# Softmax sums of four score tiles from 32 columns of ones each, in the four quarters of a bank, added up by a float32 matmul

**Profiler page.** One profiled execution on the slowest core, in us unless ns is written; L12 is line 12 of the kernel. 1 busy time (PEld: TensorE's weight loads), 2 busy tenths in 40 slices (PEclk: granted clock), 3 DMA queues, 4 the chain that ended last, 5 costly groups with the idle time before them and its releaser, 6 DMA issues.

```text
span 1816.3 us, 23417 instructions; the slowest of 8 cores (1807.1 to 1816.3 us)
## 1 busy us (share of the span) xinstructions
PE 1703.8 (94%) x8648; PEld 828.0 (46%) x8648; DVE 642.8 (35%) x1110; ACT 415.6 (23%) x684; POOL 110.7 (6%) x213
## 2 busy tenths in 40 slices
PE   4799999999996699999999999899999999999993
PEld 1344555555554455555554544344444444444441
DVE  0163112121220166566666623242122121213377
ACT  0110000000001155666555522321111111010021
POOL 3000000000001000000000010000101110100000
PEclk9999999999998799999999999999999999999997
DMA  9955433333319935667656263343665654442752
GB/s 162 170 109 101 102 87 70 74 75 70 79 39 191 173 68 118 128 134 146 145 97 131 37 100 60 58 65 64 100 102 93 109 85 75 81 77 41 191 185 93
DMA packets 73773, 185.54 MB, mean 102 GB/s; under 512 B 9152, under 2 KB 38208, under 8 KB 67392
## 3 DMA queue, kind: packets, MB, share of 16 engines
q0 software_dynamic: 30096, 110.18, 37.7%
q1 hardware_dynamic: 43568, 73.87, 14.6%
HBM read 268.76 MB, written 25.43 MB: 162 GB/s over the span
## 4 chain that ended last, share of the span: by engine, by line
PE 88%; DMA 6%; DVE 2%; issue 2%; ACT 1%; POOL 0%; another core or an unknown queue 0%; DVEq 0%; ACTq 0%; POOLq 0%
PE ps L499 36%; PE ps L529 9%; PE ps L686 9%; PE ps L536 9%; PE ps L696 5%; PE ps L582 4%; PE ps L566 3%; PE ps L589 3%; PE ps L475 3%; PE ps L483 3%; DMA R_MG<-wBvg 3%; PE ps L465 2%; DMA R_P<-wmv 1%; DMA R_P<-wA 1%; DMA R_P<-wmk 1%
## 5 line engine op out<-in xcount | busy, mean ns | idle before, releaser
L499 PE MATMUL ps<-R_XT,R_P 128*128 128x512 bf16 x3072 | 683.3, 380 | 15.5 <-ACT R_P L807 7.9
L499 PEld LDWEIGHTS ps<-R_XT,R_P 128*128 128x128 bf16 x3072 | 297.9, 98 | 373.7 <-issue 28.4
L789 ACT ACTIVATE R_P<-ps 128x512 bf16<-128x512 f32 (+1 forms) x320 | 173.1, 554 | 42.8 <-PE ps L566 27.7
L686 PE MATMUL ps<-R_Y,R_P 128*128 128x512 bf16 x768 | 168.4, 379 | 0.8 <-DVE R_Y L1106 0.8
L529 PE MATMUL ps<-R_P,R_Y 128*128 128x384 bf16 x1024 | 167.7, 326 | 0.0
L536 PE MATMUL ps<-R_MG,R_P 128*128 128x512 bf16 x768 | 167.3, 379 | 0.0
L829 ACT ACTIVATE R_P<-ps 128x512 f32<-128x512 f32 x96 | 57.3, 597 | 419.2 <-PE ps L499 419.1
L1033 DVE TENSOR_TENSOR R_P<-R_P 128x512 bf16<-128x512 bf16 (+2 forms) x336 | 121.6, 374 | 70.9 <-ACT R_P L789 65.3
L1128 DVE TENSOR_TENSOR R_P<-ps,R_P 128x512 f32<-128x512 f32 x32 | 22.1, 692 | 320.0 <-PE ps L686 320.0
L529 PEld LDWEIGHTS ps<-R_P,R_Y 128*128 128x128 bf16 x1024 | 100.2, 98 | 67.1
L566 PE MATMUL ps<-R_P,R_MG 128*128 128x512 bf16 (+3 forms) x432 | 116.0, 311 | 2.3 <-DVE R_P L1059 2.1
(11 more groups left out here) (114 smaller groups left out, 1185.7 us busy)
## 6 DMA issues: line engine op xcount, KB each, us to landing
R_P<-wA POOLq DMA_DIRECT2D x96, 512.0 KB, 5.6
R_P<-xc POOLq DMA_DIRECT2D x8, 1536.0 KB, 13.8
R_P<-wbr POOLq DMA_DIRECT2D x48, 256.0 KB, 5.2
R_MG<-kT_scr SPq DMA_DIRECT2D x8, 1024.0 KB, 21.1
R_MG<-v_scr SPq DMA_DIRECT2D x8, 1024.0 KB, 23.2
R_Y<-xown SPq DMA_DIRECT2D x8, 1024.0 KB, 11.2
out<-R_Y SPq DMA_DIRECT2D x16, 512.0 KB, 2.6
kT_scr<-R_P SPq DMA_DIRECT2D x8, 768.0 KB, 3.8
```

Source lines behind the costliest of these rows:

```text
L499: i = h.matmul(PS[bank_of[0]][:, :], lhsT=ws[sl][:, kc, :], rhs=xT[:, kc, half * 512:(half + 1) * 512], start=kc == 0, stop=kc == 15)
L686: i = h.matmul(PS[b][:, :], lhsT=wbr_sb[fc % 2][br][:, kc, :], rhs=Y[:, br * 8 + kc, half * 512:(half + 1) * 512], start=kc == 0, stop=kc ...
L789: h.activation(out=pT[k % 8][:, 0:w], in_=PS[banks.of("s", hd, ui)][:, 0:w], func=AF.Exp, scale=SCALE_A).then_inc(act_exp.handle, act_exp. ...
```

**Starting point.**

| | before |
|---|---|
| time, median of 3 runs | 1818.77 us (1817.23 to 1819.1) |
| the profiled execution: time | 1817.87 us |
| its span, slowest core | 1816.3 us (cores 1807.1 to 1816.3) |
| TensorE busy | 1703.8 us, 94% |
| VectorE busy | 642.8 us, 35% |
| ScalarE busy | 415.6 us, 23% |
| TensorE's share of the chain that ended last | 88% |
| ones matmuls of the masked units, L589, busy | 109.7 us, 368 of them |
| value matmuls, L582, busy | 115.9 us, 432 of them |
| score matmuls, L566, busy | 116.0 us, 432 of them |
| exponentials, L789, busy | 173.1 us, 320 of them |

**Task.**

```python
s_sel = jnp.einsum('bhqd,bhqrkd->bhqrk', qc, k_sel) * scale
s_own = jnp.einsum('bhqd,bhkd->bhqk', qc, k_own) * scale
logits = jnp.concatenate([s_sel.reshape(...), s_own], axis=-1)   # masked with -inf
p = jax.nn.softmax(logits.astype(jnp.float32), axis=-1).astype(v.dtype)
y_a = (p_sel @ v_sel + p_own @ v_own) * jax.nn.silu(z_a)
```

**Change tried.** The ones matmuls of four units in a row now stand together after the value matmul of the fourth. Each has 32 columns of ones and writes one quarter of the partitions of bank `2 + half`, so that the bank collects four partial sums. After the last unit VectorE copies both banks to SBUF (`dsb`), and one float32 matmul a half with a matrix of 1/32 adds the four quarters into a bank out of the rotation, from which the reciprocal reads. The semaphore that frees `pT` buffers counts fours of units instead of units, and the diagonal unit of the first half goes first, so that every part of the first group starts its quarter.

```diff
--- before.py
+++ after.py
@@ -87,8 +88,9 @@
         units += [(half, g + 1, [((g + 1, r), a + 128, h1)]) for r in (1, 2, 3)] + [(half, g + 1, [((g + 1, 0), a + 256, h1)])]
         units += [(half, g + 2, [((g + 2, 1), a + 256, h1), ((g + 2, 0), a + 384, h1)]),
                   (half, g + 2, [((g + 2, 2), a + 256, h1), ((g + 2, 3), a + 256, h1)]),
-                  (half, g + 3, [((g + 3, r), a + 384, h1) for r in (1, 2, 3)]),
-                  (half, None, [((g + i, 0), a + 128 * i, a + 128 * i + 128) for i in range(4)])]
+                  (half, g + 3, [((g + 3, r), a + 384, h1) for r in (1, 2, 3)])]
+        diagonal = (half, None, [((g + i, 0), a + 128 * i, a + 128 * i + 128) for i in range(4)])
+        units.insert(0 if half == 0 else len(units), diagonal)
     return units
 
 
@@ -155,6 +157,7 @@
         addc = sbt("addc_s", [128, 8, 16], F32)
         kms = sbt("kms", [128, 8, 32], F32)
         kmt = sbt("kmt", [128, 8, 16], F32)
+        quart = sbt("quart", [128, 128], F32)
         kmb = sbt("kmb", [128, 8, 16], BF16)
         wcb = sbt("wcb", [128, 8, 128], BF16)
         rden = sbt("rden", [128, 512], F32)
@@ -204,6 +207,7 @@
         top8 = P(49, 64, F32).rearrange("p (t e) -> p t e", t=8)
         selb, selT = P(49.25, 128), P(49.5, 128)
         mtmp = P(50, 512, F32)
+        dsb = [P(52 + 2 * i, 512, F32) for i in range(2)]
         qT = [P(56 + 2 * i, 1024) for i in range(2)]
         kt_sb = [R_MG[:, i * 4096:(i + 1) * 4096] for i in range(2)]
         vh_sb = [R_MG[:, 8192 + i * 4096:8192 + (i + 1) * 4096].rearrange("p (n d) -> p n d", n=32) for i in range(2)]
@@ -328,7 +332,7 @@
                 stream(("qc", 2 * c), ("qc", 2 * c + 1), ("zc", 2 * c), ("zc", 2 * c + 1))
                 if c == 1:
                     e.wait_ge(dve_fin, 7, 1, "y")
-                    e.wait_ge(pe_att, "pv", 7, NU - 1)
+                    e.wait_ge(pe_att, "pv", 7, NU // 4 - 1)
                     load_wbr(0)
                     load_wbr(1)
             stream(("g0", 0), ("g1", 0), ("g2", 0))
@@ -413,7 +417,7 @@
                 store_sel(h, e, hd)
                 for g in range(8):
                     load_mask(hd, g)
-                e.wait_ge(pe_att, "pv", hd - 1, NU - 1)
+                e.wait_ge(pe_att, "pv", hd - 1, NU // 4 - 1)
                 if hd + 1 < 8:
                     load_kt(hd + 1)
                     load_vh(hd + 1)
@@ -572,23 +576,41 @@
                 e.wait_ge(l_vh[hd % 2], hd)
                 if ui == FIRST[half]:
                     banks.take(e, (half,), ("o", hd, half), (dve_fin, hd, half, "o"))
-                    banks.take(e, (2 + half,), ("d", hd, half), (dve_fin, hd, half, "r"))
+                    banks.take(e, (2 + half,), ("d", hd, half), (dve_fin, hd, half, "d"))
                 e.wait_ge(dve_msk, hd, ui)
                 first, last = ui == FIRST[half], ui == LAST[half]
                 p, base = pT[(hd * NU + ui) % 8], 512 * half
                 c = 0
                 for n, ((kg, r), x0, x1) in enumerate(parts):
                     end = last and n == len(parts) - 1
-                    h.matmul(PS[half][:, x0 - base:x1 - base], lhsT=vh_sb[hd % 2][:, k_pos(kg, r), :], rhs=p[:, c:c + x1 - x0], start=first, stop=end)
+                    h.matmul(PS[half][:, x0 - base:x1 - base], lhsT=vh_sb[hd % 2][:, k_pos(kg, r), :], rhs=p[:, c:c + x1 - x0], start=first and n == 0, stop=end)
                     c += x1 - x0
-                if g is None:
-                    i = h.matmul(PS[2 + half][:, :], lhsT=onesb[:], rhs=p, start=first, stop=last)
-                else:
-                    c = 0
-                    for (kg, r), x0, x1 in parts:
-                        i = h.matmul(PS[2 + half][:, x0 - base:x1 - base], lhsT=onesb[:], rhs=p[:, c:c + x1 - x0], start=first, stop=False)
-                        c += x1 - x0
-                i.then_inc(pe_att.handle, pe_att.up("pv", hd, ui))
+                if ui % 4 == 3:
+                    sums(hd, ui // 4)
+
+            def sums(hd, four):
+
+                half = UNITS[4 * four][0]
+                first, last, base = 4 * four == FIRST[half], 4 * four + 3 == LAST[half], 512 * half
+                for n in range(4):
+                    for j in range(4):
+                        _, g, parts = UNITS[4 * four + j]
+                        if g is None and n == 0:
+                            x0, x1, c = base, base + 512, 0
+                        elif g is not None and n < len(parts):
+                            x0, x1, c = parts[n][1], parts[n][2], sum(b - a for _, a, b in parts[:n])
+                        else:
+                            continue
+                        p = pT[(hd * NU + 4 * four + j) % 8]
+                        i = h.matmul(PS[2 + half][32 * j:32 * j + 32, x0 - base:x1 - base], lhsT=onesb[:, 0:32], rhs=p[:, c:c + x1 - x0], start=first and n == 0, stop=last and (g is None or n == len(parts) - 1))
+                i.then_inc(pe_att.handle, pe_att.up("pv", hd, four))
+
+            def quarters(hd):
+
+                for half in range(2):
+                    e.wait_ge(dve_fin, hd, half, "d")
+                    b = banks.take(e, SCORES, ("den", hd, half), (dve_fin, hd, half, "r"))
+                    h.matmul(PS[b][:, :], lhsT=quart[:], rhs=dsb[half], start=True, stop=True).then_inc(pe_att.handle, pe_att.up("den", hd, half))
 
             def mix(g):
                 for hb in range(2):
@@ -615,6 +637,7 @@
                 if more:
                     block_scores(SCORES, hd + 1)
                 proj(SCORES, "zg", hd, 1)
+                quarters(hd)
                 if more:
                     proj(SCORES, "z", hd + 1, 0)
                     transpose_sel(SCORES, hd + 1)
@@ -784,7 +807,7 @@
                     w = sum(x1 - x0 for _, x0, x1 in parts)
                     k = hd * NU + ui
                     if k >= 8:
-                        e.wait_ge(pe_att, "pv", (k - 8) // NU, (k - 8) % NU)
+                        e.wait_ge(pe_att, "pv", (k - 8) // NU, (k - 8) % NU // 4)
                     e.wait_ge(pe_att, "s", hd, ui)
                     h.activation(out=pT[k % 8][:, 0:w], in_=PS[banks.of("s", hd, ui)][:, 0:w], func=AF.Exp, scale=SCALE_A).then_inc(
                         act_exp.handle, act_exp.up(hd, ui))
@@ -873,6 +896,7 @@
 
         def dve_program(h):
             e = Engine(h)
+            h.memset(quart[:], 1.0 / 32.0).then_inc(dve_c.handle, dve_c.up("quart"))
             h.memset(onesb[:], 1.0).then_inc(dve_c.handle, dve_c.up("ones"))
             e.wait_ge(l_past)
             h.tensor_scalar(out=pm1[:], in0=past_s[:], scalar1=-1.0, scalar2=BIGM, op0=ALU.add, op1=ALU.mult).then_inc(dve_c.handle, dve_c.up("pm1"))
@@ -1032,14 +1056,21 @@
                     end = c == sum(b - a for _, a, b in parts)
                     h.tensor_tensor(out=v, in0=v, in1=m, op=ALU.mult).then_inc(dve_msk.handle, dve_msk.up(hd, ui) if end else dve_msk.up(hd, ui, n))
 
+            def take_sums(hd):
+                for half in range(2):
+                    e.wait_ge(pe_att, "pv", hd, LAST[half] // 4)
+                    if hd >= 1:
+                        e.wait_ge(pe_att, "den", hd - 1, half)
+                    h.tensor_copy(out=dsb[half], in_=PS[2 + half][:, :]).then_inc(dve_fin.handle, dve_fin.up(hd, half, "d"))
+
             def finish(hd, half):
                 cs = slice(half * 512, half * 512 + 512)
-                e.wait_ge(pe_att, "pv", hd, LAST[half])
+                e.wait_ge(pe_att, "den", hd, half)
                 if half == 1:
                     e.wait_ge(dve_fin, hd, 0, "y")
                 elif hd >= 1:
                     e.wait_ge(dve_fin, hd - 1, 1, "y")
-                h.reciprocal(out=rden[:], in_=PS[2 + half][:, :]).then_inc(dve_fin.handle, dve_fin.up(hd, half, "r"))
+                h.reciprocal(out=rden[:], in_=PS[banks.of("den", hd, half)][:, :]).then_inc(dve_fin.handle, dve_fin.up(hd, half, "r"))
                 e.wait_ge(dve_fin, hd, half, "r")
                 h.tensor_tensor(out=otmp[:], in0=PS[half][:, :], in1=rden[:], op=ALU.mult).then_inc(dve_fin.handle, dve_fin.up(hd, half, "o"))
                 e.wait_ge(dve_fin, hd, half, "o")
@@ -1071,6 +1102,7 @@
                     seen(hd, ui)
                     if ui == 3 and more:
                         q_in(hd + 1)
+                take_sums(hd)
                 if more:
                     select(hd + 1)
                     turned_sel(hd + 1)
```

**After the run.** Slower: a run takes 1.6% more time than it did.

The changed kernel takes 1846.06 us (median of 4 runs, 1845.25 to 1847.51) against 1818.0 us of the kernel before beside it: ratio 1.0155, 95% interval 1.0137 to 1.0172, or 28 us slower.

The account below looks back on a forecast made before the run. TensorE was taken to bound the stage, with ScalarE nearly as full in a head's second half. 1818.8 - 14 (gain) + 10 (float32 sums) + 39 (bank waits) + 4 (clock) = 1858 us, 8 in 10 between 1840 and 1876.

Parts of the forecast that it names:

- The step that carried it: Head's end: score banks stay held until VectorE's reciprocals; 5.4 us at seven heads, 38 us, about 1 us at the last.
- the first wait: Second half of the next z projection waits 3.8 us on TensorE for its bank, at seven heads.
- a clock that falls in the pause: After the 3.8 us pause, the granted clock of z's second half may halve; 4 us added.
- the second wait: First half of u, after z's second half, waits 1.5 us more for the second reciprocal.
- The float32 sums: Two added float32 matmuls a head on TensorE, sixteen in all: 3.5 to 14 us, taken as 10.
- The gain: Ones matmuls run four abreast on TensorE: 14 us saved over eight heads, limited by the exponentials.
- 28 exponentials need 15.5 us: Second half of a head: ScalarE nearly full at 554 ns each, so TensorE gains only some 1.3 us.
- The other two terms of the gain: Savings outside the second half's exponentials: nothing in the first half, about 0.5 us a head at the last four units.
- the last four units: Units standing between projections, where packed ones matmuls were to save about 0.5 us a head.
- the waits with the clock: Bank waits at the heads' ends, 39 us, plus 4 us for the fallen clock: 43 us.
- The copies of the two banks to SBUF: Two added VectorE copies a head, claimed to hide behind the projection that follows the last unit.
- The strongest way to the other side: Exponentials close up, packed sums save 46 us, bank wait doesn't bind: 1783 us; chance of any faster result 0.05.

**Why the prediction was right.**

The main cause of the measured outcome: two float32 sums a head were put into two of the four banks through which TensorE's score tiles and projections rotate, and such a bank is free only after VectorE's reciprocal has read it. VectorE starts the reciprocals only after it has copied the transposed selection of the next head, so TensorE waited 3.74 us at each of seven heads. With the float32 sums put back into the bank that VectorE had just copied out to SBUF, and nothing else changed, the kernel took 1808.32 us (ratio 0.9937 to the kernel before). With two banks held in the kernel before, and none of the change's work in it, it took 1862.11 us (1.0228). With the reciprocals moved ahead of the copied selection it took 1822.85 us (1.0007), and the wait of 3.74 us was gone.

- The forecast was 1858 us, 1840 to 1876; 1846.06 us was measured, for the reason that was given. The step that carried it was that two projections, which TensorE runs after it has transposed the next head's selection, find their banks held until the reciprocals: the second half of the next head's z, and then u. 3.8 us were forecast for the first wait and 3.74 measured at each of seven heads; 1.5 us for the second and 1.44 measured, at the one head where the clock stayed up.
- The forecast added 4 us for a clock that falls in the pause. At six of seven heads it fell: the granted clock of the 4 us behind the pause was 0.50 at the lowest (1.2 of 2.4 GHz) and 0.66 at the highest of them. From the end of the pause to the mixing, the 48 projections took 13.8 us more than before over seven heads; the head with a full clock lost 1.60 us there, and seven of those are 11.2, so the clock added 2.6 us. That is right in kind and somewhat less than forecast, since the slow projection hides the second wait.
- The float32 sums were taken at 10 us, between 3.5 and 14. They took 13.7 us, 0.855 us for one of 512 columns, 4.0 times the 0.216 us from one bf16 matmul to the next. The Trainium skill's page "FP8 and Floating Point Precision", section "TensorE Precision Notes", says that true FP32 makes four passes through the array; the trace agrees, at 4.0.
- The gain was mis-sized: 14 us were forecast, 25.8 us came (3.23 us a head from the mixing to the block scores). The term that failed was "28 exponentials need 15.5 us", the mean length of one times their number, taken as ScalarE's floor, which left 1.3 us a head to gain in the second half. From the fifth score of the second half to its last, 2.57 us a head came. Packing is what gave it: with the ones of four units standing together but 128 columns wide, the kernel was no faster than before (ratio 1.0006). ScalarE's groups in a stretch of the second half, before and after (count, then busy us, mean ns, idle):

```profile
L789 ACT ACTIVATE R_P<-ps 128x512 bf16<-128x512 f32 (+2 forms) x28 | 15.5, 566 | 1.4
...
L812 ACT ACTIVATE R_P<-ps 128x512 bf16<-128x512 f32 (+2 forms) x28 | 13.3, 563 | 0.8 <-PE ps L570 0.3
```

After the change the mean of 563 ns times 28 would be 15.8 us, but they were busy for 13.3: back to back they overlap by about 0.09 us each ((15.8 - 13.3) / 28). The kernel before had been at 15.5 us because they came at TensorE's pace, which was busy for all 16.00 us of that stretch, not because ScalarE was full. The Trainium skill's page "ScalarE: Activation LUTs", section "What ACT_TABLE_LOAD costs", says that back-to-back ACTIVATEs overlap by about 93 ns; the trace after the change agrees.

- The other two terms of the gain were off as well. The forecast put the first half at nothing, without a reason, and 0.60 us a head came there; it gave 0.5 us to the last four units, which stand between projections, and 0.07 us came.
- The distance of 12 us between forecast and measurement is mostly this gain, 11.8 us too small. The float32 sums, taken 3.7 us too low, make up for part of it, and the waits with the clock, taken at 43 us, came to 40.7.
- The copies of the two banks to SBUF hide, as forecast: in the changed kernel, and with the sums in a bank of their own, no float32 sum waits for its copy.
- The strongest way to the other side, 1783 us, needed 46 us from the ones matmuls and no bank wait. Even with the wait taken away the kernel ends at 1808 us: the sums of four full units take 0.42 us on TensorE, not a quarter of the 0.86 they took before, and the float32 sums take back half of the 25.8 us.

**What to carry to other kernels.**

A tile put into a rotating pool of banks costs what its slowest reader makes the taker wait that many turns later: write down the turns, look up where that reader stands in its own engine's order, and give a long-held tile a bank outside the rotation. A mean length times a count is no floor for an engine whose instructions overlap; compare it with the busy time of a stretch in which they really stand back to back. And a pause on TensorE can cost more than its length: behind 26.2 us of pauses stood 13.8 us more, most of it the next wait for the same engine and 2.6 us the fallen clock.

**What the runs showed of the hardware.**

Four matmuls of 32 columns with different moving data, in the four quarters of one bank, took 0.42 us together at 512 columns against 0.86 us for four of 128 columns that stood together as well: a factor of 2, not 4, with about 0.2 us lost in all in front of and behind each group. Which part of that is the changing of the array and which is the loading of ones was not taken apart. The clock's answer to one and the same pause of 3.74 us differed from head to head of one execution: at one head the granted clock stayed at 1.00 over the next 12 us, at another it was 0.78 over 13.2 us (0.50 in the first 4 us). No run here says why.
